# Last product of both FFNs: the last three operands taken token tile by token tile

## The chip, the cores and the metric

One core of one Trainium2 chip runs the whole program. The metric is the time of one execution in device microseconds; the figure for a kernel is the median of several executions.

## What is computed

One layer of a streaming encoder on a sequence of 1024 tokens, D = 1024: an FFN, a token mixer, a second FFN, each behind an RMS norm that is shifted and scaled by vectors made from `c`; then a last norm.

```python
def rms_normalize(x):
    return x * rsqrt(mean(x * x, -1) + EPS)
def swiglu(h, w_in, w_out):                     # D_FF = 2816
    g, u = split(h @ w_in, 2, -1)
    return (silu(g) * u) @ w_out
h = modulate(rms_normalize(x), sh1, sc1)
x = x + 0.5 * gt1 * swiglu(h, w_ffn1_in, w_ffn1_out)
h = modulate(rms_normalize(x), sh2, sc2)
x = x + gt2 * hybrid_mixer(h, ...)
h = modulate(rms_normalize(x), sh3, sc3)
x = x + 0.5 * gt3 * swiglu(h, w_ffn2_in, w_ffn2_out)
return rms_normalize(x) * g_final
```

## The kernel before

Everything is float32, and each product is made of three matmuls: every operand is cut into a part `hi` that TensorE takes exactly enough (an ACT copy, `cut_hi`) and the rest `lo` (a DVE subtraction, `cut_lo`), and hi x hi, hi x lo and lo x hi are added up in PSUM.

The second half of an FFN is the class `FfnOut`. Its matrix product is done by a Strassen-like scheme with 7 products (`ORDER`: p1, p5, p6, p3, p7, p2, p4), each with J = 11 steps: 77 items (p, j), numbered n. An item has a left operand (128 x 512, from the spilled hidden values) and a right one (128 x 512, weights or sums of weights); its left operand is taken in 4 token tiles of 128, and tile i goes to a PSUM bank of its own. So an item is 4 x 3 = 12 matmuls (L1052 to L1054). The cut operands lie in a ring of 4 slots (`RING`). `used` counts finished items other than a product's last; `y_ready` counts finished tiles of products. p4 is the last product, items 66 to 76, in banks 4 to 7; items 74, 75 and 76 are its last three.

For each finished tile DVE does an eviction (`evict`, L1068: bank times gate into a small buffer of two places) and an addition onto the residual (`add`, L1077). With the addition of p4's tile i, token tile 4 + i of x is final (`final`). Then follow, for each token tile t of the 8, the steps of the norm: `square` on ACT (L103), `inverse` on POOL (L109 and L112, two instructions on 128 x 1 values), and the scaling on DVE. Tiles 0 to 3 are final with the product before, and their squares, inverses and first scalings go beside p4's items.

The two FFNs differ in what comes next. In the first (`next_mod` is set) the mixer follows: the scaling is two instructions (`scale`, L122 and L126 with the shift), PE transposes the tile (`turn`, L144, 8 small matmuls into two banks of banks 0 to 3; even tiles share two, odd tiles the others), ACT copies the hi part out (`keep_hi`, L157, two instructions) and DVE the lo part (`keep_lo`, L162, two). `turn(t)` waits for `keep_lo(t - 2)`, which frees its banks. Between `turn(2)` and `turn(5)` and their successors PE also does the first part of one of the mixer's products per tile (`first_values`, L1652 to L1654, 12 matmuls), which needs `keep_lo` of tile t - 2. The places of scaled tiles 6 and 7 are those of tiles 0 and 1, so their scalings wait for those turns. A barrier of all engines ends this part, and the mixer starts. In the second FFN the scaling is one instruction that makes the output in place (`scale_out`, L1436), and SP stores each tile as it is scaled; the last store ends the program.

Each engine works its own queue in the order in which the code issues, and waits only on counters. The tail of the DVE code is written out by hand: in the first FFN (e, a for eviction and addition of tile i, s for scaling, k for `keep_lo`) it issues e0, e1 a0, e2 a1 k0, e3 a2 k1, a3 s4 k2, s5 k3, s6 k4, s7 k5, k6, k7; in the second the same without the k. ACT issues `keep_hi(0)`, `square(4)`, `keep_hi(1)`, `square(5)`, and so on. Ahead of the tail DVE cuts two pieces of the mixer's weights in the first FFN (`after.cut_lo`, L1638).

Of the kernel before, what the change touches and what calls it, by code (L numbers as in the profile page):

```python
# [12 lines left out]
P = 128  # L13
# [917 lines left out]
class FfnOut:  # L931
# [14 lines left out]
    TARGET = {"p1": (0, 0), "p5": (1, 1), "p6": (0, 1), "p3": (0, 1), "p7": (1, 1), "p2": (0, 0), "p4": (1, 0)}  # L946
    J, STAGES, RING = 11, 12, 4
    EARLY = 8
    EVICT_AT = ((3, 5, 7, 9), (2, 3, 4, 5))
    X_AT = (5, 7, 9, 11, 13, 15, 17, 19)  # L950

# [80 lines left out]
    def cut_lo(self, dve, n):  # L1032
        for i, (hi, lo, source) in enumerate(((self.buf.a_hi, self.buf.a_lo, self.a_source(n)),
# [2 lines left out]
            dve.tensor_tensor(self.op(lo, n), source, self.op(hi, n).bitcast(F32), ALU.subtract)\  # L1036
                .then_inc(self.lo_done, 1)

    def multiply(self, pe, n):
        p, j = self.items[n]  # L1040
        at = self.ORDER.index(p)
        pe.wait_ge(self.lo_done, 2 * n + 2)
        for i in range(4):
            bank = (4 if p in self.X else 0) + i
            if j == 0 and p not in ("p1", "p5"):
                before = max(k for k in range(at) if (self.ORDER[k] in self.X) == (p in self.X))
                pe.wait_ge(self.evicted, 4 * before + i + 1)
            cols = slice(i * P, (i + 1) * P)
            a_hi, a_lo = self.op(self.buf.a_hi, n)[:, cols], self.op(self.buf.a_lo, n)[:, cols]
            w_hi, w_lo = self.op(self.buf.w_hi, n), self.op(self.buf.w_lo, n)  # L1050
            dst, first = self.c.bank[:, bank, :], j == 0 and p in self.FRESH
            pe.matmul(dst, a_hi, w_hi, start=first, stop=False, skip_group_check=True)  # L1052
            pe.matmul(dst, a_hi, w_lo, start=False, stop=False, skip_group_check=True)  # L1053
            mm = pe.matmul(dst, a_lo, w_hi, start=False, stop=True, skip_group_check=True)  # L1054
            if j == self.J - 1:
                mm.then_inc(self.y_ready, 1)
        if j < self.J - 1:
            mm.then_inc(self.used, 1)

    def evict(self, dve, p, i):  # L1060
        at, d = self.ORDER.index(p), self.TARGET[p][1]
# [22 lines left out]
def ffn(core, tag, buf, halved, weights, w_out, spill, x_dram, gate_row, next_mod=None, g_final=None, out=None,  # L1084
# [3 lines left out]
    nc, KD, D, NS = core.nc, core.KD, core.D, core.NS  # L1088
# [4 lines left out]
    if start_in:  # L1093
# [9 lines left out]
    fo = FfnOut(core, tag, buf, w_out, spill)  # L1103
    start = Start(core, *start_in, buf, halved) if start_in else None
    norm = Norm(core, tag + "n", buf.shift[:, :], buf.scale1[:, :], buf.junk[:, :], buf.xn, 0,
                (0, 1, 2, 3, 4, 5, 0, 1), dve_tiles=range(NS), all_dve=True)
# [17 lines left out]
    with nc.Block() as block:  # L1124

        @block.sync
        def _(sp):
# [13 lines left out]
            for b in range(STEPS):  # L1141
# [17 lines left out]
                if b == LAST:  # L1159
                    sp.wait_ge(weights.lo_done, weights.before(STEPS))  # L1160
                    for n in range(fo.EARLY):
                        fo.load_a(sp, n)
# [12 lines left out]
            for n in range(len(fo.items)):  # L1175
                if n >= fo.EARLY:
                    fo.load_a(sp, n)
# [62 lines left out]
        @block.scalar  # L1240
        def _(act):
            def keep_s1(b, g):
                act.wait_ge(p_ready, weights.after(b, "p1", g))
                if b and g == 0:
                    act.wait_ge(made["a12"], b)
                elif b > FIRST:
                    act.wait_ge(c21_made, 2 * (b - FIRST))
                elif b:
                    act.wait_ge(spilled["a12"], 16)
                    act.wait_ge(made["s4"], 1)  # L1250
                act.copy(part(g, S1), core.bank[:, g, :]).then_inc(s1_kept, 1)  # L1251

            def silu11(b):
                act.wait_ge(p_ready, weights.after(b, "p2", 0))
                if b:
                    act.wait_ge(spilled["s2"], 16 * b)
                    act.wait_ge(made["s4"], b)
                act.activation(part(0, C11), core.bank[:, 0, :], ACT.Silu).then_inc(g11_done, 1)

            def silu(b, i, made):  # L1260
                act.wait_ge(made, 2 * (b - FIRST) + 1)
                act.activation(part(0, i), part(0, i), ACT.Silu).then_inc(silu_done, 1)

            def next_op(b, m):
                if m < N - weights.R:
                    weights.cut_hi(act, b, m + weights.R, p_ready)
                elif b < LAST:
                    weights.cut_hi(act, b + 1, m + weights.R - N, p_ready)

            if start:  # L1270
                start.act_lead(act)
                plain.scalar(act, p_ready, g11_done, lambda i: part(0, i), (C11, S1, U2, U3))
            else:
                lead.scalar(act, lambda g: keep_s1(0, g))
                halved.cut_hi(act, "t2")
            for b in range(FIRST, STEPS):
                for m in range(N):
                    if m < 2 and (b or start):
                        keep_s1(b, m)
                    if m == 2:  # L1280
                        silu11(b)
                    if weights.order(b)[m // 2] == "p5" and m % 2:
                        silu(b, U3, c22_made)
                    if m == 11:
                        silu(b, U2, c12_made)
                    if m == 13:
                        silu(b, S1, c21_made)
                    next_op(b, m)
                    if b == FIRST and m in (1, 3, 5):
                        halved.cut_hi(act, {1: "t3", 3: "t1", 5: "t4"}[m])  # L1290
                    if b == LAST and m in (11, 13):
                        fo.cut_hi(act, (m - 11) // 2)
            for n in range(2, len(fo.items)):
                fo.cut_hi(act, n)
                if 70 <= n < 74:
                    act.wait_ge(fo.added, fo.final(n - 70))
                    norm.square(act, n - 70)
            if next_mod is not None:
                act.wait_ge(fo.lo_done, 2 * len(fo.items) - 1)
                after.cut_hi(act)  # L1300
            for t in range(NS):
                if next_mod is not None:
                    norm.keep_hi(act, t)
                if t < 4:
                    act.wait_ge(fo.added, fo.final(t + 4))
                    norm.square(act, t + 4)

        @block.vector
        def _(dve):
# [122 lines left out]
            def scale_out(t):  # L1432
                if t == 0:
                    dve.wait_ge(norm.loaded, 16)
                dve.wait_ge(norm.rms_done, t + 1)
                dve.scalar_tensor_tensor(core.xres[:, t, :], core.xres[:, t, :], core.rms[:, 2, t:t + 1],  # L1436
                                         buf.scale1[:, :], ALU.mult, ALU.mult).then_inc(norm.scaled, 1)

            for n in range(1, len(fo.items)):
                fo.sum_w(dve, n + 1)  # L1440
                fo.cut_lo(dve, n)
                at, j = divmod(n, fo.J)
                if at >= 1 and j in fo.EVICT_AT[at == 6]:
                    fo.evict(dve, fo.ORDER[at - 1], fo.EVICT_AT[at == 6].index(j))
                if at >= 1 and j - 1 in fo.EVICT_AT[at == 6]:
                    fo.add(dve, fo.ORDER[at - 1], fo.EVICT_AT[at == 6].index(j - 1))
                if 72 <= n < 75:
# [8 lines left out]
                after.cut_lo(dve)  # L1456
            else:
                scale_out(3)
            for t in range(NS + 2):
                if t < 4:  # L1460
                    fo.evict(dve, "p4", t)
                if 1 <= t < 5:
                    fo.add(dve, "p4", t - 1)
                if next_mod is None:
                    if 4 <= t < NS:
                        scale_out(t)
                else:
                    if 4 <= t < NS:
                        norm.scale(dve, t)
                    if t >= 2:  # L1470
                        norm.keep_lo(dve, t - 2)

        @block.tensor
        def _(pe):
# [46 lines left out]
                    if start and m == 7 and b == start.STEPS + 1:  # L1521
                        start.pe_finish(pe)
            pe.wait_ge(c12_made, 2 * (STEPS - FIRST))
            for n in range(len(fo.items)):
                if n == fo.J:
                    pe.wait_ge(c21_made, 2 * (STEPS - FIRST))
                fo.multiply(pe, n)
            if next_mod is not None:
                for t in range(NS):
                    norm.turn(pe, t)  # L1530
                    if 2 <= t < 6:
                        pe.wait_ge(norm.lo_done, 2 * (t - 2) + 2)
                        pe.wait_ge(fo.evicted, 4 * len(fo.ORDER) - 4 + t - 1)
                        after.first_values(pe, t - 2)
# [27 lines left out]
class MixerStart:  # L1562

    EARLY = 4

# [78 lines left out]
    def first_values(self, pe, t):  # L1644

        c, tok = self.core, slice(t * P, (t + 1) * P)
        for k in range(self.EARLY):
            slot, cols = k // 2, slice(k % 2 * BANK, (k % 2 + 1) * BANK)
# [8 lines left out]
def mixer(core, ms, w_mix_in, b_fox_f, b_m_i, b_m_f, w_conv, b_conv, g_mhn, w_mix_out,  # L1657
# [224 lines left out]
    with nc.Block() as block:  # L1882
# [518 lines left out]
        def _(pe):  # L2401
# [26 lines left out]

            by_token(pe, C_V, v_ready, v_waits, lambda k, t: k < ms.EARLY and t < 4, ms.values_bank)
            pe.wait_ge(logf_done, 1)  # L2430
# [473 lines left out]
```

## Time and profile before

| | us |
|---|---|
| median of 3 runs | 1984.18 |
| lowest, highest | 1982.39, 1986.35 |
| span of the profiled execution | 1982.4 |
| PE busy in it | 1909.2 (96%) |
| DVE, ACT, POOL busy | 1160.8, 757.2, 843.1 |
| end of the last product, first FFN / second FFN (last matmul starts) | 705.23 / 1968.78 |

The span runs from the first to the last instruction of the profiled execution, which is as long as the fastest of the three runs. PE is busy nearly all the time; the stretches in which it isn't are where other engines set the end. Times in a timeline are microseconds from the start of the span. Matmuls are pipelined: a matmul of 0.39 us starts every 0.23 us.

### The profile page before, as it was taken

How to read it: one execution, taken by the hardware profiler on the slowest of the kernel's cores; microseconds unless marked ns; L12 is line 12 of the kernel's file. 1: busy time of each engine (PE TensorE's matmuls, PEld its weight loads, DVE VectorE, ACT ScalarE, POOL GpSimd, SP SyncE). 2: the span in 40 equal slices, each digit the busy share in tenths (PEclk: the TensorE clock that was granted, in tenths of full speed). 3: DMA queues.
4: the chain of work that ended last, by engine and by line, in shares of the span. 5: the costliest groups of instructions: out<-in, count | busy, mean ns of one | idle time of the engine just before them, and what ended most of it. 6: DMA issues, size and time to landing. Idle time of an engine off the chain costs nothing. (4 is left out here: it accounts for less than half of the span.)

```text
span 1982.4 us, 25496 instructions
## 1 busy us (share of the span) xinstructions
PE 1909.2 (96%) x9368; PEld 1567.8 (79%) x9368; DVE 1160.8 (59%) x1696; ACT 757.2 (38%) x1382; POOL 843.1 (43%) x612
## 2 busy tenths in 40 slices
PE   7999999999999989999999998998999999999997
PEld 6878888888888867777778887776888888888886
DVE  5876666654777871454514556468345345458777
ACT  4542223222444432544513444234233333334444
POOL 1597887674000111000011241389788788700003
PEclk9999999999999989999999999999999999999999
DMA  9165666633976301311112112613233232168652
GB/s 340 51 200 181 191 192 194 192 117 118 366 240 195 109 22 30 121 44 43 64 33 69 52 35 86 212 64 122 85 128 103 88 123 99 56 235 331 206 184 85
DMA packets 208107, 267.94 MB, mean 135 GB/s; under 512 B 14302, under 2 KB 125170, under 8 KB 206450
## 3 DMA queue, kind: packets, MB, share of 16 engines
q1 hardware_dynamic: 207986, 266.34, 40.2%
q8 instruction: 75, 1.23, 0.3%
q14 instruction: 46, 0.38, 0.1%
HBM read 211.16 MB, written 53.03 MB: 133 GB/s over the span
## 5 line engine op out<-in xcount | busy, mean ns | idle before, releaser
L446 POOL TENSOR_TENSOR ffn_ring_b<-ffn_raw_in,ffn_ring_b 128x512 fp32r<-128x512 f32 x156 | 222.5, 1435 | 112.3 <-ACT ffn_ring_b L441 112.2
L1052 PE MATMUL bank<-ffn_w_hi,ffn_a_hi 128*128 128x512 f32 x616 | 240.2, 390 | 1.2 <-DVE ffn_w_lo L1036 1.2
L1053 PE MATMUL bank<-ffn_w_lo,ffn_a_hi 128*128 128x512 f32 x616 | 239.7, 389 | 0.0
L1054 PE MATMUL bank<-ffn_w_hi,ffn_a_lo 128*128 128x512 f32 x616 | 239.7, 389 | 0.0
L1806 POOL TENSOR_TENSOR mx_w_lo<-mx_raw_w,mx_w_hi 128x1024 fp32r<-128x1024 f32 x26 | 62.7, 2422 | 358.3 <-ACT mx_w_hi L1609 291.4
L109 POOL TENSOR_SCALAR rms<-rms 128x1 f32<-128x1 f32 x24 | 13.9, 580 | 459.5 <-ACT ffn_junk L103 446.2
L441 ACT CAST ffn_ring_b<-ffn_raw_in 128x512 fp32r<-128x512 f32 x160 | 99.3, 622 | 267.4 <-PE bank L1507 255.6
L1025 ACT CAST ffn_a_hi<-ffn_a_stage 128x512 fp32r<-128x512 f32 x154 | 95.6, 621 | 197.3 <-PE bank L1054 191.8
L1319 DVE TENSOR_TENSOR ffn_u<-bank,ffn_u 128x512 f32<-128x512 f32 x106 | 72.9, 688 | 158.1 <-PE bank L1507 158.0
L1036 DVE TENSOR_TENSOR ffn_a_lo<-ffn_a_stage,ffn_a_hi 128x512 fp32r<-128x512 f32 x154 | 106.3, 690 | 68.2 <-ACT ffn_a_hi L1025 68.2
L446 POOL TENSOR_TENSOR ffn_ring_a_lo<-ffn_raw_in,ffn_ring_a_hi 128x512 fp32r<-128x512 f32 x96 | 132.2, 1388 | 32.0 <-ACT ffn_ring_a_hi L441 30.0
L1505 PE MATMUL bank<-h_hi,ffn_ring_a_hi 128*128 128x512 f32 x340 | 133.7, 393 | 6.3 <-ACT ffn_g L1251 5.9
L1052 PEld LDWEIGHTS bank<-ffn_w_hi,ffn_a_hi 128*128 128x128 f32 x616 | 115.6, 188 | 27.3 <-DVE ffn_w_lo L1036 2.2
L1054 PEld LDWEIGHTS bank<-ffn_w_hi,ffn_a_lo 128*128 128x128 f32 x616 | 115.6, 188 | 24.0
L1053 PEld LDWEIGHTS bank<-ffn_w_lo,ffn_a_hi 128*128 128x128 f32 x616 | 115.6, 188 | 23.9
L1505 PE MATMUL bank<-t_hi,ffn_ring_b 128*128 128x512 f32 x340 | 133.2, 392 | 1.2 <-DVE t_lo L294 1.2
L1506 PE MATMUL bank<-h_lo,ffn_ring_a_hi 128*128 128x512 f32 x340 | 133.3, 392 | 0.0
L1505 PE MATMUL bank<-h_hi,ffn_ring_b 128*128 128x512 f32 x332 | 130.0, 392 | 3.3 <-issue 1.6
L1507 PE MATMUL bank<-h_hi,ffn_ring_a_lo 128*128 128x512 f32 x340 | 133.2, 392 | 0.0
L1506 PE MATMUL bank<-t_lo,ffn_ring_b 128*128 128x512 f32 x340 | 132.4, 389 | 0.0
L1507 PE MATMUL bank<-t_hi,ffn_ring_b 128*128 128x512 f32 x340 | 132.3, 389 | 0.0
L1319 DVE TENSOR_TENSOR ffn_g<-bank,ffn_g 128x512 f32<-128x512 f32 x106 | 72.8, 687 | 100.9 <-PE bank L1507 100.8
(379 smaller groups left out, 4754.5 us busy)
## 6 DMA issues: line engine op xcount, KB each, us to landing
ffn_raw_in<-in_w_ffn_in SPq DMA_DIRECT2D x88, 512.0 KB, 6.0
ffn_a_stage<-hidden SPq DMA_DIRECT2D x154, 256.0 KB, 3.4
ffn_w_stage<-in_w_ffn_out SPq DMA_DIRECT2D x132, 256.0 KB, 3.2
ada_rest<-in_w_ada SPq DMA_DIRECT2D x64, 448.0 KB, 4.0
hidden<-ffn_u SPq DMA_DIRECT2D x88, 256.0 KB, 2.0
hidden<-ffn_g SPq DMA_DIRECT2D x66, 256.0 KB, 2.0
mx_raw_w<-in_w_mix_in SPq DMA_DIRECT2D x28, 512.0 KB, 4.6
xres<-in_x SPq DMA_DIRECT2D x16, 512.0 KB, 9.3
```

The source lines that it names most:

```text
L441: act.copy(self.hi(q), self.source(b, m)).then_inc(self.hi_done, 1)
L446: pool.tensor_tensor(self.lo(q), self.source(b, m), self.hi(q).bitcast(F32), ALU.subtract)\
L1025: act.copy(self.op(self.buf.a_hi, n), self.a_source(n)).then_inc(self.hi_done, 1)
L1036: dve.tensor_tensor(self.op(lo, n), source, self.op(hi, n).bitcast(F32), ALU.subtract)\
L1052: pe.matmul(dst, a_hi, w_hi, start=first, stop=False, skip_group_check=True)
L1053: pe.matmul(dst, a_hi, w_lo, start=False, stop=False, skip_group_check=True)
L1054: mm = pe.matmul(dst, a_lo, w_hi, start=False, stop=True, skip_group_check=True)
L1319: dve.tensor_tensor(dst, core.bank[:, bank_of(b, p) + g, :], src, ALU.add).then_inc(made, 1)
L1505: pe.matmul(dst, w_hi, h_hi, start=(fresh and k == 0), stop=False, skip_group_check=True)
L1506: pe.matmul(dst, w_hi, h_lo, start=False, stop=False, skip_group_check=True)
L1507: mm = pe.matmul(dst, w_lo, h_hi, start=False, stop=(k == 3), skip_group_check=True)
L1806: pool.tensor_tensor(lo, raw_w[:, slot, :], hi.bitcast(F32), ALU.subtract).then_inc(w_lo_done[slot], 1)
```

## The change

The items 74 to 76 are no longer multiplied one after the other. `multiply_by_tile` goes over the four token tiles, and in each over the three items, so that a tile of p4 is complete every 9 matmuls. `multiply` keeps the other 74 items; the body that multiplies one tile is its own method. The counter `used` is no longer raised for items 74 and 75. DVE's tail is ordered anew, by hand: in the first FFN it issues e0 a0 e1 a1 e2 a2 s4 e3 a3 s5 s6 k0 s7 k1 k2 k3 k4 k5 k6 k7, in the second the same without the k. ACT in the first FFN issues squares 4, 5, 6, then `keep_hi(0)`, square 7, and `keep_hi(1)` to `keep_hi(7)`; in the second, the four squares as before.

```diff
+    BY_TILE = 3
+    def multiply_by_tile(self, pe):
+
+        last = range(len(self.items) - self.BY_TILE, len(self.items))
+        for i in range(4):
+            for n in last:
+                if i == 0:
+                    pe.wait_ge(self.lo_done, 2 * n + 2)
+                mm = self.multiply_tile(pe, n, i)
+            mm.then_inc(self.y_ready, 1)
+
     def multiply(self, pe, n):
         p, j = self.items[n]
-        at = self.ORDER.index(p)
         pe.wait_ge(self.lo_done, 2 * n + 2)
         for i in range(4):
...
+            mm = self.multiply_tile(pe, n, i)
             if j == self.J - 1:
                 mm.then_inc(self.y_ready, 1)
         if j < self.J - 1:
             mm.then_inc(self.used, 1)
+
+    def multiply_tile(self, pe, n, i):
+        p, j = self.items[n]
+        at = self.ORDER.index(p)
...
+        pe.matmul(dst, a_hi, w_hi, start=first, stop=False, skip_group_check=True)
+        pe.matmul(dst, a_hi, w_lo, start=False, stop=False, skip_group_check=True)
+        return pe.matmul(dst, a_lo, w_hi, start=False, stop=True, skip_group_check=True)
@@ scalar
-            for t in range(NS):
-                if next_mod is not None:
+            for t in range(4, NS):
+                if next_mod is not None and t == NS - 1:
+                    norm.keep_hi(act, 0)
+                act.wait_ge(fo.added, fo.final(t))
+                norm.square(act, t)
+            if next_mod is not None:
+                for t in range(1, NS):
                     norm.keep_hi(act, t)
-                if t < 4:
-                    act.wait_ge(fo.added, fo.final(t + 4))
-                    norm.square(act, t + 4)
@@ vector
-            for t in range(NS + 2):
-                if t < 4:
-                    fo.evict(dve, "p4", t)
-                if 1 <= t < 5:
-                    fo.add(dve, "p4", t - 1)
-                if next_mod is None:
-                    if 4 <= t < NS:
-                        scale_out(t)
-                else:
-                    if 4 <= t < NS:
-                        norm.scale(dve, t)
-                    if t >= 2:
-                        norm.keep_lo(dve, t - 2)
+            for t in range(4, NS + 8):
+                if t < NS:
+                    fo.evict(dve, "p4", t - 4)
+                    fo.add(dve, "p4", t - 4)
+                if 6 <= t < NS + 2:
+                    if next_mod is None:
+                        scale_out(t - 2)
+                    else:
+                        norm.scale(dve, t - 2)
+                if next_mod is not None and t >= NS:
+                    norm.keep_lo(dve, t - NS)
@@ tensor
-            for n in range(len(fo.items)):
+            for n in range(len(fo.items) - fo.BY_TILE):
                 if n == fo.J:
                     pe.wait_ge(c21_made, 2 * (STEPS - FIRST))
                 fo.multiply(pe, n)
+            fo.multiply_by_tile(pe)
```

## Rows read from the trace of the kernel before

**Rows 1.** The page: span, and busy time, share and instructions of each engine

```profile
span 1982.4 us, 25496 instructions
PE 1909.2 (96%) x9368; PEld 1567.8 (79%) x9368; DVE 1160.8 (59%) x1696; ACT 757.2 (38%) x1382; POOL 843.1 (43%) x612
```

**Rows 2.** Timeline, PE, first FFN's end: start, us, what, [idle before <-releaser]

```profile
699.89 0.50 PE L1052 MATMUL bank<-ffn_w_hi,ffn_a_hi 128*128 128x512 f32 x1
...
705.23 0.39 PE L1054 MATMUL bank<-ffn_w_hi,ffn_a_lo 128*128 128x512 f32 x1
...
710.23 1.94 PE L144 MATMUL bank<-ident,ffn_xn_t 128*128 128x128 f32 x8 [2.86 <-DVE h_lo L162]
...
715.28 1.03 PE L144 MATMUL bank<-ident,ffn_xn_t 128*128 128x128 f32 x8
...
718.89 1.03 PE L144 MATMUL bank<-ident,ffn_xn_t 128*128 128x128 f32 x8
...
727.83 1.06 PE L144 MATMUL bank<-ident,ffn_xn_b 128*128 128x128 f32 x8 [0.68 <-DVE h_lo L162]
732.05 0.30 PE L2404 MATMUL bank<-ident,mx_const_rows 44*128 44x44 f32 x1 [3.16 <-PEq L65]
```

**Rows 3.** Timeline, DVE, first FFN's end

```profile
700.35 0.68 DVE L1036 TENSOR_TENSOR ffn_w_lo<-ffn_t_high,ffn_w_hi 128x512 fp32r<-128x512 f32 x1
...
705.68 1.28 DVE L1068 TENSOR_TENSOR ffn_tmp<-bank,ffn_gate 128x512 f32<-128x512 f32 x2
706.88 0.68 DVE L1077 TENSOR_TENSOR xres<-ffn_tmp,xres 128x512 f32<-128x512 f32 x1
707.60 0.69 DVE L1068 TENSOR_TENSOR ffn_tmp<-bank,ffn_gate 128x512 f32<-128x512 f32 x1
...
708.80 1.28 DVE L162 TENSOR_TENSOR h_lo<-bank,h_hi 128x512 fp32r<-128x512 f32 x2
...
713.00 1.28 DVE L122 SCALAR_TENSOR_TENSOR ffn_xn_t<-xres,rms,ffn_scale 128x1024 f32<-128x1024 f32 x1
714.31 1.22 DVE L126 TENSOR_TENSOR ffn_xn_t<-ffn_xn_t,ffn_shift 128x1024 f32<-128x1024 f32 x1
715.45 1.28 DVE L162 TENSOR_TENSOR h_lo<-bank,h_hi 128x512 fp32r<-128x512 f32 x2
...
729.11 1.29 DVE L162 TENSOR_TENSOR h_lo<-bank,h_hi 128x512 fp32r<-128x512 f32 x2 [0.24 <-ACT h_hi L157]
```

**Rows 4.** Stretches: length, busy (x) of PE, PEld, DVE, ACT, POOL, clock, DMA

```profile
710.20:713.20 3.00, 2.97 (x11) 2.77 (x12) 3.00 (x6) 2.13 (x5) 1.04 (x2) 0.51 0.00 0
...
1380.40:1386.30 5.90, 5.87 (x15) 4.74 (x16) 0.89 (x1) 1.87 (x4) 5.90 (x6) 0.56 0.23 89
```

**Rows 5.** Timeline, PE, second FFN: first matmul of item 74, last of item 76's tile 0

```profile
1960.84 0.39 PE L1052 MATMUL bank<-ffn_w_hi,ffn_a_hi 128*128 128x512 f32 x1
...
1966.74 0.39 PE L1054 MATMUL bank<-ffn_w_hi,ffn_a_lo 128*128 128x512 f32 x1
```

**Rows 6.** Timeline, DVE, second FFN's end

```profile
1960.43 0.68 DVE L1036 TENSOR_TENSOR ffn_w_lo<-ffn_t_high,ffn_w_hi 128x512 fp32r<-128x512 f32 x1
...
1967.23 1.37 DVE L1068 TENSOR_TENSOR ffn_tmp<-bank,ffn_gate 128x512 f32<-128x512 f32 x2 [4.39 <-PE bank L1054]
1968.52 0.68 DVE L1077 TENSOR_TENSOR xres<-ffn_tmp,xres 128x512 f32<-128x512 f32 x1
...
1974.09 1.28 DVE L1436 SCALAR_TENSOR_TENSOR xres<-xres,rms,ffn_scale 128x1024 f32<-128x1024 f32 x1 [0.44 <-POOL rms L112]
...
1978.10 1.28 DVE L1436 SCALAR_TENSOR_TENSOR xres<-xres,rms,ffn_scale 128x1024 f32<-128x1024 f32 x1 [0.72 <-POOL rms L112]
```

**Rows 7.** Timeline, POOL, second FFN's end: first and third square's inverse

```profile
1970.47 0.19 POOL L109 TENSOR_SCALAR rms<-rms 128x1 f32<-128x1 f32 x1 [8.95 <-ACT ffn_junk L103]
...
1974.14 1.29 POOL L109 TENSOR_SCALAR rms<-rms 128x1 f32<-128x1 f32 x1
1975.51 0.55 POOL L112 TENSOR_TENSOR rms<-rms,neg_half 128x1 f32<-128x1 f32 x1
```

More of the change, by code:

```diff
@@ L1037, in cut_lo @@
                 .then_inc(self.lo_done, 1)
+    def multiply_by_tile(self, pe):
[6 more added lines that the diff above has]
+            mm.then_inc(self.y_ready, 1)
     def multiply(self, pe, n):
         p, j = self.items[n]
-        at = self.ORDER.index(p)
         pe.wait_ge(self.lo_done, 2 * n + 2)
         for i in range(4):
[L1044 to L1054, printed above, removed]
+            mm = self.multiply_tile(pe, n, i)
             if j == self.J - 1:
@@ L1058, in multiply @@
             mm.then_inc(self.used, 1)
+    def multiply_tile(self, pe, n, i):
+        p, j = self.items[n]
+        at = self.ORDER.index(p)
+        bank = (4 if p in self.X else 0) + i
+        if j == 0 and p not in ("p1", "p5"):
+            before = max(k for k in range(at) if (self.ORDER[k] in self.X) == (p in self.X))
+            pe.wait_ge(self.evicted, 4 * before + i + 1)
+        cols = slice(i * P, (i + 1) * P)
+        a_hi, a_lo = self.op(self.buf.a_hi, n)[:, cols], self.op(self.buf.a_lo, n)[:, cols]
+        w_hi, w_lo = self.op(self.buf.w_hi, n), self.op(self.buf.w_lo, n)
+        dst, first = self.c.bank[:, bank, :], j == 0 and p in self.FRESH
+        pe.matmul(dst, a_hi, w_hi, start=first, stop=False, skip_group_check=True)
+        pe.matmul(dst, a_hi, w_lo, start=False, stop=False, skip_group_check=True)
+        return pe.matmul(dst, a_lo, w_hi, start=False, stop=True, skip_group_check=True)
     def evict(self, dve, p, i):
```

## Prediction

> **What bounds the kernel now.** I read the page first: PE is busy 96% of the span [rows 1], so a change pays only where PE stands still, and the diff touches two such places: the ends of the two FFNs. Names used here: e, a are eviction (L1068) and addition (L1077) of p4's token tile 0 to 3; s4 to s7 are the scalings (L122 and L126 in the first FFN, L1436 in the second); k0 to k7 are `keep_lo` (L162, two instructions each); turn t is PE's transpose of tile t (L144).
>
> First FFN, PE's and DVE's timelines side by side [rows 2, 3]. The last product ends at 705.46 with its last row at 705.23. DVE then works without a gap, e0 e1 a0 e2 a1 k0 e3 a2 k1 a3 s4 k2 s5 k3 ..., from 705.68 to k7's end at 730.40; after that comes the barrier, and PE's next stage starts at 732.05. DVE looks like the bound, but the reader is to see PE's waits: turn 2 starts at 710.23 after 2.86 us of idling for k0, because it reuses the bank of turn 0. From there PE has its own chain: turn 2 and the first values product of the mixer to 715.28, then turn plus product every 3.61 (715.28, 718.89, and so on to turn 6), and turn 7 at 727.83, which waited 0.68 for k5. So two chains of nearly the same length end together, and k0 starts PE's.
>
> Second FFN, DVE, POOL and ACT [rows 5 to 7]. PE ends soon after 1968.78 (9 pitches behind the row of 1966.74) and the rest is a tail to 1982.4: e and a, and then scalings every 2.0 us (1974.09, one at 1976.09, 1978.10), though one takes 1.28. The last store of `out_y` follows s7.
>
> **Part 1, PE's order.** The last three operands (n = 74, 75, 76) are used tile by tile. No instruction is added; 36 matmuls at (1966.74 - 1960.84) / 26 = 0.227 us [rows 5]. One tile takes 9 x 0.227 = 2.04. What is new is that tile 0 needs all three operands at its start. Second FFN: PE starts n = 74 at 1960.84 and n = 76's first matmul at 1960.84 + 6 x 0.227 = 1962.2; DVE's last cut ends at 1960.43 + 0.68 = 1961.1 [rows 6]. No wait, 1.1 us of slack. First FFN: DVE cuts n = 75 just in time today (PE resumes at 699.89 behind it) and n = 76 at 700.35 + 0.68 = 701.03 [rows 2, 3]. In the new order PE is at n = 75 after 3 matmuls instead of 12, 2.04 earlier, so it idles some 2.2 us and then 0.5 more; from 701.03 there remain 30 matmuls, 6.8 us: the product ends at 707.9 instead of 705.5. This 2.4 us is hidden: DVE is in the mixer's cuts until 705.68, tile 0 is ready at 701.7, and e3 comes at 712 by the order below. If PE went at half that pace all the time (30 x 0.454 = 13.6, to 714.6) it would cost 2.5. Nine matmuls in a row into one bank: the values products put twelve there, in 3.61 less the turn (0.8 to 1.03, its matmuls overlap), so 0.215 to 0.235 each [rows 2], -0.4 to +0.3 us for 36, and I take 0.
>
> **Part 2, the second FFN's tail.** e0 comes 0.49 after the start of its tile's last matmul (1966.74 to 1967.23 [rows 5, 6]). New tiles end 2.04 apart, the last as today: e0 at 1963.14, e1 1965.18, e2 1967.22, e3 not before 1969.26. A dependent pair has 0.72 between starts (706.88, 707.60 [rows 3]), so a0 1963.86, a1 1965.90, a2 1967.94. POOL's first instruction starts 1.95 after the addition does (1968.52, 1970.47 [rows 6, 7]) and the inverse is there 0.19 + 0.08 + 0.55 later (the pause from 1975.43 to 1975.51, and the second instruction): s4 is ready by 1967.3 at latest and starts behind a2 at 1968.54, so e3 goes 0.5 late, 1969.74, and a3 1970.46. s7 can follow a3 by 1.95 + 0.82 + 0.05 = 2.82: 1973.3, and behind s5 (1971.06) and s6 at 1.28 each, 1973.6. Against 1978.10 that is 4.5 us of gain. But POOL's two tiny instructions do not run beside DVE's scaling: the one at 1974.14 took 1.29 and ended with the scaling of 1974.09 (1975.37), while at 1970.47 the same took 0.19 [rows 6, 7]. So today's 2.0 us per scaling is scaling plus a held inverse. With that pace s5, s6, s7 start at 1971.06, 1973.07, 1975.07: gain 3.0. I take 3.1, near the row of 2.0; ends 2.0 (one more hold of 1.1) and 4.5. The Trainium skill (SBUF — State Buffer, section Who interferes with whom) says that a VectorE instruction with two SBUF inputs and a GpSimd one that reads SBUF exclude each other for a whole instruction, while an eviction, with one SBUF input, excludes nothing; this speaks against pulling scalings close behind additions. The trace agrees at 1974.14 (1.29 against 0.19); by the rule the sum is 1990.7, without it 1989.2. Stores are unhidden only for s7, as today, and SP's order is kept.
>
> **Part 3, the first FFN's tail.** DVE's order becomes e0 a0 e1 a1 e2 a2 s4 e3 a3 s5 s6 k0 s7 k1 k2 ... k7. The work is the same, but k0 moves from third to behind s6. Paces [rows 3]: evict or add 0.60 free, 0.72 dependent; scaling with shift 1.31 + 1.14 = 2.45; k 1.20 (its two instructions at the free pace). From 705.68: a2 at 709.04, s4 709.64, e3 712.09 (bank ready 707.9, so no wait), a3 712.81, s5 713.41, s6 715.87, k0 718.3. If POOL's inverse is held by s5 as in part 2, s6 comes 0.6 later and k0 at 718.9. Today k0 starts at 708.80 and turn 2 follows 1.43 later; so turn 2 starts at 719.7 to 720.3 in place of 710.23, 9.5 to 10.1 later. What PE has to do after it is the same chain, 730.40 - 710.23 = 20.2 us, less the 0.68 that turn 7 waited; DVE's k's are then always ahead of it. So the end moves by 9.5 - 0.7 = 8.8 to 9.4.
>
> PE's clock: after today's idle of 2.86 the granted clock was 0.51 for 710.20 to 713.20 (1.2 GHz), which costs 715.28 - 710.23 - 3.61 = 1.4 us; elsewhere it was low for longer, 0.56 over the 5.9 us from 1380.40 [rows 4]. The new idle is about 10 us, so the slow stretch can be twice as long: 0 to 1.2 more. I take 9.5 in all, ends 8.0 (full clock at once) and 10.7. The barrier follows (1.65 to 732.05) and moves with it, as nothing ahead of it is waiting for anything else.
>
> Moved on the other queues: ACT does squares 4 to 6, `keep_hi` 0, square 7, `keep_hi` 1 to 7; `keep_hi` 1 stands behind square 7 (some 714.7) but only k1 (722) waits for it: nothing. POOL's inverses keep their order; SP's queue is untouched.
>
> **The sum**: +9.5 - 3.1 = +6.4. The profiled span is 1982.4, as the lowest of the three runs, 1.8 below their median; both parts are differences, so they go onto the median: 1984.2 + 6.4 = 1990.6.
>
> **Rivals.** (A) The forecast, 1990.6. (B) The other side: the first FFN's end is set by DVE's total alone. For it: DVE has hardly a gap from 705.68 to 730.40, and the total is unchanged; then the end stays, and with POOL unheld the second FFN gives 4.5: 1979.7. It decides by turn 2: PE's chain has 0.68 of slack, so turn 2 would have to start before 710.9; against it stands that it waits for k0 [rows 2]. (C) The held inverse eats more of part 2, each of POOL's instructions behind a DVE instruction of its own; gain 1.5, so 1984.2 + 9.5 - 1.5 = 1992.2. For it: the rows of 1.29; against: evictions and waits of DVE leave gaps. (D) The kind ends of both, 8.0 and 4.5: +3.5, 1987.7. For it: the inverse at 1970.47 was not held; against: PE will start cold.
>
> **How the numbers follow.** A 0.72, C 0.08, D 0.14, B 0.06. About 0.2% (4.0 us) is what a measurement of this kernel can tell from no change. A and C lie above, D within, B below: slower 0.77, same 0.16, faster 0.07, with a little of A given to noise. The range for 8 in 10 takes the ends of A, 8.0 - 4.5 = +3.5 to 10.7 - 2.0 = +8.7, cut a little above: 1987.0 to 1993.0.
>
> **What would show it.** In the changed trace: turn 2 near 720 waiting for k0, PE idle for about 10 us before it; the first FFN's next stage near 741.5; PE idle of about 2 us before n = 75; in the second FFN e0 near 1963 and s7 about 3 us earlier against the start of the last product, with POOL's instructions ending together with scalings. Wrong would be: turn 2 before 712, or POOL never longer than 0.6 in the tail.

## The result, and the profile after

| | before | after |
|---|---|---|
| median of 6 runs each, us | 1985.53 | 1992.60 |
| ratio, 95% interval | | 1.0032 [1.0022, 1.0042] |
| span of the profiled execution | 1982.4 | 1991.0 |
| first FFN: from e0 to the mixer's first matmul | 26.37 | 36.33 |
| second FFN: from the start of the product's last matmul to s7 | 9.32 | 5.51 |

The change makes the kernel 7.1 us slower (the median of before, over six runs now, is 1985.53). It does what it is meant to do in the second FFN, 3.8 us, and loses 10.0 in the first. The names e, a, s, k and turn are those of the prediction.

Timeline of after, PE, first FFN's end; it answers to [rows 2]:

```profile
699.92 0.50 PE L1071 MATMUL bank<-ffn_w_hi,ffn_a_hi 128*128 128x512 f32 x1 [2.06 <-DVE ffn_w_lo L1037]
...
701.12 0.79 PE L1071 MATMUL bank<-ffn_w_hi,ffn_a_hi 128*128 128x512 f32 x1 [0.24 <-DVE ffn_w_lo L1037]
...
709.29 0.39 PE L1073 MATMUL bank<-ffn_w_hi,ffn_a_lo 128*128 128x512 f32 x1
...
719.83 1.94 PE L144 MATMUL bank<-ident,ffn_xn_t 128*128 128x128 f32 x8 [8.40 <-DVE h_lo L162]
...
725.80 1.03 PE L144 MATMUL bank<-ident,ffn_xn_t 128*128 128x128 f32 x8
...
742.05 0.30 PE L2420 MATMUL bank<-ident,mx_const_rows 44*128 44x44 f32 x1 [3.48 <-PEq L65]
```

The line to look at is turn 2 at 719.83: it starts 9.6 us later than before (710.23), and everything behind it, up to the mixer's first matmul, is late by some 10 us. Its wait for `keep_lo` has grown only from 2.86 to 8.40 us, since the product ahead of it ends 4.1 us later (709.52 instead of 705.46). DVE in the same stretch; it answers to [rows 3]:

```profile
705.72 0.68 DVE L1083 TENSOR_TENSOR ffn_tmp<-bank,ffn_gate 128x512 f32<-128x512 f32 x1
...
709.70 1.29 DVE L122 SCALAR_TENSOR_TENSOR ffn_xn_t<-xres,rms,ffn_scale 128x1024 f32<-128x1024 f32 x1
...
712.16 0.68 DVE L1083 TENSOR_TENSOR ffn_tmp<-bank,ffn_gate 128x512 f32<-128x512 f32 x1
...
715.95 1.28 DVE L122 SCALAR_TENSOR_TENSOR ffn_xn_a<-xres,rms,ffn_scale 128x1024 f32<-128x1024 f32 x1
...
718.40 1.28 DVE L162 TENSOR_TENSOR h_lo<-bank,h_hi 128x512 fp32r<-128x512 f32 x2
...
727.05 1.29 DVE L162 TENSOR_TENSOR h_lo<-bank,h_hi 128x512 fp32r<-128x512 f32 x2 [2.52 <-ACT h_hi L157]
730.69 1.29 DVE L162 TENSOR_TENSOR h_lo<-bank,h_hi 128x512 fp32r<-128x512 f32 x2 [2.35 <-ACT h_hi L157]
```

DVE is busy without a gap from e0 to k2; then it waits 2.3 to 2.5 us ahead of k3, k4, k5 and k6, each time for ACT's copy of the next turned tile, where before it had hardly a gap up to k7. So the end no longer has two chains of nearly one length: PE's chain alone sets it, and it starts when k0 is done. As DVE has no gap between e0 and k0, the later end of the product delays nothing there.

Granted clock of PE in after (columns as in [rows 4]):

```profile
701.10:704.20 3.10, 3.08 (x7) 2.48 (x8) 3.06 (x3) 1.59 (x3) 0.00 (x0) 0.50 0.00 0
...
719.80:724.80 5.00, 4.97 (x16) 4.32 (x17) 4.70 (x6) 1.17 (x2) 0.00 (x0) 0.50 0.00 0
```

Both stretches stand behind an idle PE (2.06 and 0.24 us; 8.40 us) and run at 1.2 GHz.

Second FFN, DVE and then POOL of after; they answer to [rows 6] and [rows 7]. The product's last matmul starts at 1981.16:

```profile
1975.54 0.69 DVE L1083 TENSOR_TENSOR ffn_tmp<-bank,ffn_gate 128x512 f32<-128x512 f32 x1 [0.31 <-PE bank L1073]
...
1980.96 1.28 DVE L1453 SCALAR_TENSOR_TENSOR xres<-xres,rms,ffn_scale 128x1024 f32<-128x1024 f32 x1
...
1983.48 2.47 DVE L1453 SCALAR_TENSOR_TENSOR xres<-xres,rms,ffn_scale 128x1024 f32<-128x1024 f32 x2
1986.67 1.28 DVE L1453 SCALAR_TENSOR_TENSOR xres<-xres,rms,ffn_scale 128x1024 f32<-128x1024 f32 x1 [0.72 <-POOL rms L112]
```

```profile
1982.31 0.19 POOL L109 TENSOR_SCALAR rms<-rms 128x1 f32<-128x1 f32 x1 [0.86 <-ACT ffn_junk L103]
1982.58 0.55 POOL L112 TENSOR_TENSOR rms<-rms,neg_half 128x1 f32<-128x1 f32 x1
1984.83 1.17 POOL L109 TENSOR_SCALAR rms<-rms 128x1 f32<-128x1 f32 x1 [1.70 <-ACT ffn_junk L103]
1986.09 0.55 POOL L112 TENSOR_TENSOR rms<-rms,neg_half 128x1 f32<-128x1 f32 x1
```

s5 and s6 now follow one another without a gap (1983.48, two instructions), since the inverse of tile 6 is there by 1983.13. Only that of tile 7 is late: its first instruction takes 1.17 us and ends at 1986.00, just behind s6 (1985.95).

### The profile page after: what moved, and what is told of

It is laid out like the page before. It is cut to its first block and busy times, and to the rows that moved or that the text cites. A ratio compares the mean times of both kernels' runs of the same rounds, so it can differ in the third digit from the quotient of the medians.

```text
span 1991.0 us, 25496 instructions
## 1 busy us (share of the span) xinstructions
PE 1911.2 (96%) x9368; PEld 1568.9 (79%) x9368; DVE 1163.8 (58%) x1696; ACT 757.1 (38%) x1382; POOL 841.5 (42%) x612
```

## The experiments

The theory: the loss is the place of k0 in DVE's queue, since PE's chain in the first FFN starts from it; the gain is the second FFN's, and the two add up. The rivals: the loss is PE's new order itself (its idle and the slow clock behind it); or DVE's total sets the end and the order of its steps doesn't matter. Of each kernel the table has the starts, in us, of e0, turn 2, turn 3 and the mixer's first matmul in the first FFN, the last less e0, and s7 less the product's last matmul in the second. K-earlier, k-later and S6-on-ACT ran once each, so their traces are read and not their times.

| | e0 | turn 2 | turn 3 | mixer | mixer - e0 | s7 - last matmul |
|---|---|---|---|---|---|---|
| before | 705.68 | 710.23 | 715.28 | 732.05 | 26.37 | 9.32 |
| after | 705.72 | 719.83 | 725.80 | 742.05 | 36.33 | 5.51 |
| second-only | 704.23 | 708.78 | 712.44 | 730.61 | 26.38 | 5.51 |
| first-only | 705.16 | 719.27 | 724.76 | 741.01 | 35.85 | 9.32 |
| order-only | 705.62 | 710.64 | 714.30 | 732.47 | 26.85 | 7.23 |
| clock-kept | 706.19 | 720.30 | 723.99 | 740.26 | 34.07 | 5.51 |
| k-earlier | 706.39 | 718.05 | 724.02 | 740.26 | 33.87 | 5.51 |
| k-later | 704.23 | 720.79 | 726.43 | 742.67 | 38.44 | 5.51 |
| cut-on-POOL | 705.60 | 711.12 | 716.32 | 732.94 | 27.34 | 5.51 |

**Second-only: the second FFN alone is changed.** ACT, DVE and PE take the old order where `next_mod` is set.

```diff
...
+            by_tile = fo.BY_TILE if next_mod is None else 0
-            for n in range(len(fo.items) - fo.BY_TILE):
+            for n in range(len(fo.items) - by_tile):
...
-            fo.multiply_by_tile(pe)
+            if by_tile:
+                fo.multiply_by_tile(pe)
```

> Only the second FFN has the change (tile order on PE, new DVE order); the first FFN is as before. If the loss sits in the first FFN's tail alone, the mixer's first matmul is again at 732 as before, and the last scaling starts 5.5 us behind the product's last matmul instead of 9.3: some 3.8 us faster than before, about 0.998. If the second FFN's gain exists only because the whole kernel was late (rival), the last scaling stays near 9.3 and the time is that of before.

Measured: 1981.61 against 1985.32 of before on the same chip, 0.998 [0.997, 0.9989]; s7 5.51 us behind the last matmul, the first FFN as before (26.38). The gain is 3.7 us where 3.8 was expected. This version is faster than both kernels.

Its first FFN, which has the old order, also shows which of the two chains sets the end there. Turns 2 and 7 of second-only:

```profile
708.78 1.07 PE L144 MATMUL bank<-ident,ffn_xn_t 128*128 128x128 f32 x8 [2.85 <-DVE h_lo L162]
...
726.38 1.06 PE L144 MATMUL bank<-ident,ffn_xn_b 128*128 128x128 f32 x8 [2.07 <-DVE h_lo L162]
```

PE had no slow stretch in it (turn 3 follows turn 2 after 3.66 us, in before after 5.05). Yet the mixer starts as far behind e0 as before: turn 7 only waits 2.07 us for k5 instead of 0.68. So in the old order DVE's chain sets the end, and the 1.4 us that before's slow stretch cost PE are hidden behind it.

**First-only: the first FFN alone is changed**, with the condition turned round (`next_mod is not None`).

> Only the first FFN has the change; the second is as before. If the two parts add up, the mixer's first matmul is at 742 (10 us later than before), the last scaling of the second FFN again 9.3 us behind the product's last matmul, and the time 9 to 10 us above before (1.005). Rival: the parts interact through what lies between them (the mixer, the clock), and the sum of this kernel's and the other half's difference misses the whole change by over 2 us.

Measured: 1994.60 against 1985.32, 1.0044 [1.0029, 1.0059], 9.3 us more; mixer 35.85 us behind e0, 9.5 more than before; second FFN 9.32 as before. The halves add up to -3.7 + 9.3 = +5.6 against +7.1 for the whole, which the intervals (1.0 to 1.5 tenths of a per cent to either side, 2 to 3 us) do not tell apart. The rival of an interaction isn't needed.

**Order-only: PE's order alone.** Both tails keep the old order of DVE and ACT.

```diff
-            for t in range(4, NS + 8):
-                if t < NS:
-                    fo.evict(dve, "p4", t - 4)
-                    fo.add(dve, "p4", t - 4)
...
+            for t in range(NS + 2):
+                if t < 4:
+                    fo.evict(dve, "p4", t)
+                if 1 <= t < 5:
+                    fo.add(dve, "p4", t - 1)
...
+                    if t >= 2:
+                        norm.keep_lo(dve, t - 2)
```

> PE takes the last three operands tile by tile in both FFNs, but DVE and ACT keep their old order. Theory of the queue (the loss is the place of the first keep_lo behind three scalings): the product of the first FFN still ends 4 us later (709.5, with the idle and the slow stretch), but turn 2 starts at 712 instead of 719.8 and the mixer at 733.5, 1 to 2 us later than before; the second FFN's last scaling comes 2 to 3.4 us earlier than before relative to the product's end; sum -2 to +0.5. Rival (the loss is PE's order, its idle of 2 us and the slow clock behind it): the mixer starts at 736 or later and most of the 10 us stays.

Measured: 1983.89 against 1985.32, 0.9991 [0.9981, 1.0]. PE has the same idle of 2.06 us in the product, but no slow stretch behind it: the product ends at 707.95 and not at the 709.5 that was expected, and turn 2 (710.64) and the mixer (732.47) come earlier than expected too. The mixer comes 26.85 us behind e0, 0.5 more than before; k0 waits 0.38 us for ACT's copy of turn 0, which is late with the product. So of the 10 us PE's order by itself is about 0.5, here without a slow stretch; the rest comes with the order of DVE and ACT. No run has the new order of DVE with PE's old one, but in after DVE's queue from e0 to k0 has no gap in which it could wait for PE. In the second FFN the order of PE alone gives 9.32 - 7.23 = 2.1 of the 3.8 us, DVE's the other 1.7.

**K-earlier and k-later: k0 one scaling earlier, and one later,** in the changed kernel.

```diff
+            if next_mod is not None:
+                for step in 'e0 a0 e1 a1 e2 a2 s4 e3 a3 s5 k0 s6 k1 s7 k2 k3 k4 k5 k6 k7'.split():
+                    t = int(step[1])
+                    {"e": lambda: fo.evict(dve, "p4", t), "a": lambda: fo.add(dve, "p4", t),
+                     "s": lambda: norm.scale(dve, t), "k": lambda: norm.keep_lo(dve, t)}[step[0]]()
+            else:
...
```

In k-later the list has `s5 s6 s7 k0 k1 k2` there.

> The changed kernel, with keep_lo 0 of the first FFN one scaling earlier in DVE's queue (a3 s5 k0 s6 k1 s7 k2 ...). Measured from e0 of the first FFN, the changed kernel has turn 2 after 14.1 us and the mixer's first matmul after 36.3. If k0's place sets PE's chain, both come one scaling with shift (2.45 us) earlier: 11.7 and 33.9, and up to 0.9 more at the mixer if the shorter idle shortens the slow stretch. Rival (DVE's total sets the end, the order of its steps does not): the mixer stays at 36.3.

> The changed kernel, with keep_lo 0 of the first FFN one scaling later (s5 s6 s7 k0 k1 ...). If k0's place sets PE's chain: turn 2 2.45 us later, 16.6 us behind e0 instead of 14.1, and the mixer at 38.8 instead of 36.3. Rival (DVE's total sets it): the mixer stays at 36.3.

Measured, from e0: turn 2 after 11.66 and 16.56 (after: 14.11), mixer after 33.87 and 38.44 (36.33). One scaling of 2.45 us moves turn 2 by 2.45 to either side, and the mixer by 2.46 and 2.11; the missing 0.3 of k-later is a shorter slow stretch behind turn 2 (turn 3 follows after 5.64 instead of 5.97). DVE's work is the same in all three. That rules out, for the changed kernel, the rival by which its total sets the end, and it is the answer of order-only from another side.

**Clock-kept: PE is busy ahead of turn 2.** The changed kernel with 32 matmuls more, whose result nobody reads.

```diff
                 for t in range(NS):
+                    if t == 2:
+                        pe.wait_ge(fo.evicted, 25)
+                        for i in range(32):
+                            pe.matmul(core.bank[:, 4, :], fo.op(buf.a_hi, 76)[:, 0:P], fo.op(buf.w_hi, 76),
+                                      start=True, stop=True, skip_group_check=True)
                     norm.turn(pe, t)
```

> The changed kernel, with 32 matmuls added (7.3 us at full pace) in the 8.4 us in which PE idles ahead of turn 2 in the first FFN; they write a bank that is cleared before its next use. If the slow stretch behind turn 2 comes from that idling, turn 2 still starts at 719.8, but turn 3 follows after 3.6 to 3.8 us instead of 5.97, and the mixer starts at 739.7 instead of 742.05; 2.3 us below the changed kernel, so some 5 above before. Rival: the stretch is slow for another reason (transposes, waits on DVE): turn 3 stays 6 us behind turn 2 and nothing changes.

Measured: the mixer 34.07 us behind e0 in place of 36.33, 2.26 less; turn 3 follows turn 2 after 3.69. Stretches of clock-kept (columns as in [rows 4]):

```profile
711.30:718.80 7.50, 7.50 (x35) 5.88 (x32) 7.36 (x8) 3.21 (x8) 4.64 (x5) 1.00 0.00 1
720.30:724.00 3.70, 3.70 (x21) 3.06 (x22) 3.67 (x5) 1.08 (x2) 0.00 (x0) 1.00 0.00 0
```

The clock is 1.00 (2.4 GHz) where after had 0.50 (1.2 GHz). So the slow stretch comes with the idling, and it holds 2.3 us of after's tail. Before had 1.4 us of the kind on PE, but hidden behind DVE's chain (second-only). So with PE at 2.4 GHz behind turn 2 in both kernels the first FFN loses 34.07 - 26.38 = 7.7 us instead of 10.0. The whole: 1988.80 against 1985.32, 1.0013 [1.0003, 1.0022], 3.5 above before by the medians and 0.6 to 4.4 by the interval, a little less than the some 5 expected.

**S6-on-ACT: one scaling of the second FFN goes to ACT.** As second-only, with one scaling of DVE taken away from POOL's last inverse; the gain of that tile is left out.

```diff
+                if next_mod is None:
+                    act.wait_ge(norm.scaled, 6)
+                    act.wait_ge(norm.rms_done, 7)
+                    act.activation(core.xres[:, 6, :], core.xres[:, 6, :], ACT.Copy,
+                                   scale=core.rms[:, 2, 6:7]).then_inc(norm.scaled, 1)
...
-                            scale_out(t - 2)
+                            if t == 9:
+                                dve.wait_ge(norm.scaled, 7)
+                            if t != 8:
+                                scale_out(t - 2)
```

> Only the second FFN changed, and there the scaling of tile 6 goes to ACT, which multiplies it by its inverse norm and leaves out the learned gain of that tile; DVE has nothing to do while POOL makes the last inverse, and s7 waits for ACT's scaling. If DVE's scaling holds POOL: POOL's first instruction for tile 7 takes 0.19 to 0.3 us instead of 1.17, and s7 starts 0.7 to 1.0 us earlier, 4.5 to 4.8 us behind the product's last matmul instead of 5.5. Rival (POOL is slow at that place for a reason of its own, as its waits): 1.1 to 1.2 us again, and s7 at 5.5.

POOL's last inverse in it:

```profile
1972.45 0.19 POOL L109 TENSOR_SCALAR rms<-rms 128x1 f32<-128x1 f32 x1 [1.70 <-ACT ffn_junk L103]
1972.72 0.55 POOL L112 TENSOR_TENSOR rms<-rms,neg_half 128x1 f32<-128x1 f32 x1
```

0.19 instead of 1.17, with the same wait (1.70) in front of it; s7 at 1973.59, 4.81 us behind the last matmul instead of 5.51, and held there by ACT's scaling (its wait is 1.22 for that). So it was DVE's scaling that held POOL, for 1.0 us. This agrees with the Trainium skill (SBUF — State Buffer, Who interferes with whom), which has a VectorE instruction with two SBUF inputs and a GpSimd instruction that reads SBUF exclude each other.

**Cut-on-POOL: the mixer's cuts leave DVE,** an attempt at a faster first FFN on top of second-only.

```diff
-                after.cut_lo(dve)
...
                 for t in range(4):
                     norm.inverse(pool, t)
+                pool.wait_ge(fo.lo_done, 2 * len(fo.items))
+                after.cut_lo(pool)
```

> Only the second FFN changed; in the first, the old order, but the two cuts of the mixer's weights (2.35 us of DVE right ahead of e0) go to POOL, which idles there. If the old tail is two chains that both start with e0 (DVE's total of 24 us, and PE's from k0), e0 comes up to 2.0 us earlier (tile 0 is ready then), turn 2 and the mixer 1.5 to 2.0 us earlier, and the whole is 1 to 2 us below the kernel with only the second FFN changed: 0.997 of before. Rival (POOL's large instructions, 2.4 us each, hold DVE's and the inverses at that place): nothing is gained, or up to 2 us lost.

Measured: 1983.01, 0.9985 [0.9976, 0.9994] of before, so nothing gained over second-only (0.998); mixer 27.34 us behind e0 instead of 26.38. DVE of this kernel:

```profile
702.38 3.30 DVE L126 TENSOR_TENSOR ffn_xn_t<-ffn_xn_t,ffn_shift 128x1024 f32<-128x1024 f32 x1
705.60 1.27 DVE L1083 TENSOR_TENSOR ffn_tmp<-bank,ffn_gate 128x512 f32<-128x512 f32 x2
706.79 1.65 DVE L1092 TENSOR_TENSOR xres<-ffn_tmp,xres 128x512 f32<-128x512 f32 x1
```

POOL's two instructions ran from 701.77 to 707.90. The 2.35 us that DVE no longer spends on the cuts it loses to being held: 3.30 in place of 1.22 for a shift, 1.65 in place of 0.68 for an addition, 3.1 us together. So e0 comes at 705.60, no earlier than before. The rival was right here.

## Why the prediction held, step by step

**The sign and the size.** +6.4 was forecast, the medians differ by 7.1. By the two places alone it is +9.96 - 3.81 = +6.15. That this is so near to the forecast is in part luck: the loss was taken 0.5 us too small and the gain 0.7 too small, and the two misses cancel. The time of 1990.6 was put on a median of before over three runs, which over six is 1.35 higher. The profiled spans differ by 8.6; the 2.4 that are left lie between the mixer's first matmul and the end of the second FFN's product, in code that the change does not touch. Mostly it is the mixer: from its first matmul to the last transposes ahead of the second FFN's steps it took 605.7 us in before, 607.5 in after, and 605.9 to 608.6 in the seven kernels of the table below after, second-only (606.9) among them, whose first FFN is the old one. So this part is not put down to the change.

**Part 1, PE's order.** Forecast: idle 2.2 and 0.5 us in the first FFN, the product's end at 707.9, all hidden. Measured: 2.06 and 0.24, the end at 709.5. The 1.6 us that were missed are the stretch at half clock behind the idle, which the text had only as a bound; it was hidden, since the last eviction stands behind s4 and comes at 712.16. DVE's queue without a gap shows it; order-only, whose product had no slow stretch, can't.

**Part 2, the second FFN.** Relative to the last matmul e0, s4, e3, a3 and s5 were forecast at -5.64, -0.24, 0.96, 1.68 and 2.28 and came at -5.62, -0.20, 0.99, 1.71 and 2.32. s6 was put at 4.29 and came at 3.52, s7 at 6.29 and 5.51. The mis-sized term is the held inverse: it was charged to s6 and to s7 at today's 2.0 us per scaling, and fell on s7 alone, because square 6 runs beside s4 and POOL makes that inverse (1982.31 to 1983.13) while DVE is at the last eviction and at the start of a3. S6-on-ACT shows what the one that stayed costs: s7 0.7 us earlier without it, where ACT's scaling is then the limit. The mechanism was right, the gain 3.8 instead of 3.1.

**Part 3, the first FFN.** k0 was forecast at 718.3 to 718.9 and came at 718.40; turn 2 at 719.7 to 720.3 and came at 719.83. The inverses were not late here (s6 at 715.95 against 715.87 without a hold). PE's chain behind turn 2 was taken as that of before less the 0.68 us of waiting and 0 to 1.2 more for the clock: it was 0.92 more. 9.60 - 0.68 + 0.92 = 9.84, measured 9.96, forecast 9.5. This counts the clock as the 0.92 by which PE's chain grew. Taken away, it gives back 2.26 us (clock-kept), because before's own 1.44 were hidden behind DVE's chain and the slow stretch of after is not. The idle ahead of turn 2 was 8.4 us and not some 10, since the product ended later than forecast.

**The rivals.** B, by which DVE's total sets the end, has its premise right for before (second-only) and falls for the changed kernel with k-earlier and k-later: turn 2 moved by 9.6 us, far more than PE's slack of 0.68. C, more holding of POOL ahead of the last scalings, was the wrong way: there was less. D's kind end of the first FFN (8.0) is what clock-kept makes of it, 34.07 - 26.37 = 7.7; after hasn't it, because PE idles ahead of turn 2.

## What to carry to other kernels

A queue that is always busy can still be in the wrong order: ask of each of its steps who waits for it, and put first the step that starts another engine's chain; here one scaling of 2.45 us ahead of `keep_lo` moves the first FFN's end by 2.1 to 2.5 us. A queue with hardly a gap may set the end in one order (before) and not in the next (after), so its total alone says little. The same reordering helps where nothing but the end of the same chain follows (the second FFN) and hurts where a chain of another engine hangs on a step that it pushes back, so such a change is tried at each place by itself (second-only: 0.998, the whole: 1.0032).

## What the runs showed of the hardware beyond that

The hold between DVE and POOL goes both ways: two POOL instructions of some 3 us each held a DVE shift and an addition for 3.1 us in all (cut-on-POOL), so idle time of POOL beside a busy DVE wasn't free for these large two-input instructions.

The same idle of 2.06 us of PE in the first FFN's product was followed by a slow stretch in after, clock-kept and k-earlier, and by none in first-only, order-only and k-later: from the first matmul of item 76 to the end of the product it took 8.4 us in after (701.12 to 709.52) and 6.9 in order-only (701.03 to 707.95). In the same way PE's idle ahead of turn 2 was 2.86 us in before and 2.85 in second-only, and the granted clock behind it 0.51 in the one [rows 4] and 1.00 in the other. What decides between them no run here shows.

In the mixer, 16 small matmuls behind the same wait took 2.05 us in before and 3.56 in after, in code that is the same; they took 3.49 in second-only and 2.05 in first-only, so it doesn't go with the change of the first FFN:

```profile
1230.15 3.56 PE L2628 MATMUL bank<-mx_mkT,mx_mqT 128*128 128x128 f32 x16 [1.01 <-ACT mx_mqT L2163]
```

This is part of the 1.8 us by which the mixer was longer in after.
